# One VectorE compare for the plain one-hot rows of two gate batches

**Trace summary.** How to read it: one execution, slowest core, us unless ns; L and a number is a source line. 1 busy time by engine, 2 the same in 40 slices (tenths; PEclk the granted TensorE clock), 3 DMA queues, 4 the chain that set the end, 5 groups by cost and what they waited for, 6 DMA issues and landing times.

```text
span 2644.6 us, 44294 instructions
## 1 busy us (share of the span) xinstructions
PE 2529.0 (96%) x14328; PEld 2222.0 (84%) x14328; DVE 1970.4 (75%) x3589; ACT 1288.2 (49%) x1917; POOL 744.9 (28%) x754
## 2 busy tenths in 40 slices
PE   7889997999989999999999999899998999999998
PEld 5779976898889897888888888789897888888887
DVE  6868757787668998567777777678997577777776
ACT  4755547665543165444444444573165544444443
POOL 0300004000000100245555555230101255555554
PEclk9989999999999999999999999999999999999999
DMA  5145651556544413666666666434424666666664
GB/s 194 58 136 181 199 148 36 164 179 202 170 152 160 152 57 106 211 185 190 190 190 190 190 190 183 143 109 155 130 62 127 208 189 190 191 189 191 190 191 143
DMA packets 169936, 424.66 MB, mean 161 GB/s; under 512 B 13373, under 2 KB 65981, under 8 KB 169070
## 3 DMA queue, kind: packets, MB, share of 16 engines
q1 hardware_dynamic: 166832, 418.86, 52.0%
q10 hardware_dynamic: 3006, 4.49, 0.5%
HBM read 420.11 MB, written 3.18 MB: 160 GB/s over the span
## 4 chain that ended last, share of the span: by engine, by line
PE 86%; DVE 7%; ACT 3%; issue 2%; DMA 1%; DVEq 0%; POOL 0%; ACTq 0%; SPq 0%; POOLq 0%
PE PS L467 18%; PE PS L468 18%; PE PS L469 18%; PE PS L731 13%; PE PS L813 8%; PE PS L733 7%; PE PS L841 3%; DVE oh L2221 1%; DVE lo L1512 1%; ACT arena L1078 1%; PE PS L788 1%; PE PS L640 0%; DVE arena L1931 0%; DVE oh L2218 0%; DVE arena L1720 0%
## 5 line engine op out<-in xcount | busy, mean ns | idle before, releaser
L1512 DVE TENSOR_TENSOR lo<-raw,hi 128x1024 fp32r<-128x1024 f32 x716 | 1061.2, 1508 | 501.9 <-ACT hi L979 500.8
L979 ACT ACTIVATE hi<-raw 128x1024 fp32r<-128x1024 f32 x716 | 747.2, 1053 | 302.1 <-PE PS L469 285.7
L467 PE MATMUL PS<-hi,Ah 128*128 128x512 f32 x1024 | 403.0, 394 | 11.2 <-DVE lo L1512 7.1
L468 PE MATMUL PS<-lo,Ah 128*128 128x512 f32 x1024 | 402.6, 393 | 0.0
L469 PE MATMUL PS<-hi,Al 128*128 128x512 f32 x1024 | 400.1, 391 | 0.0
L731 PE MATMUL PS<-xx,hi 128*128 128x512 f32 x1504 | 371.4, 389 | 0.0
L731 PEld LDWEIGHTS PS<-xx,hi 128*128 128x128 f32 x1504 | 282.3, 188 | 58.6
L467 PE MATMUL PS<-xx,hi 128*128 128x256 f32 x1152 | 328.2, 285 | 2.6 <-DVE xx L1560 2.6
L468 PE MATMUL PS<-xx,hi 128*128 128x256 f32 x1152 | 327.1, 284 | 0.0
L469 PE MATMUL PS<-xx,lo 128*128 128x256 f32 x1152 | 326.9, 284 | 0.0
L1417 ACT ACTIVATE gl<-gl 128x256 f32<-128x256 f32 x188 | 78.7, 418 | 483.2 <-DVE gl L2264 483.2
(11 more groups left out here) (247 smaller groups left out, 3566.5 us busy)
## 6 DMA issues: line engine op xcount, KB each, us to landing
raw<-in_peer_u SPq DMA_DIRECT2D x256, 512.0 KB, 3.6
raw<-in_peer_v SPq DMA_DIRECT2D x256, 512.0 KB, 4.4
raw<-in_ffn_w_up SPq DMA_DIRECT2D x88, 512.0 KB, 3.7
raw<-in_ffn_w_down SPq DMA_DIRECT2D x44, 512.0 KB, 4.2
raw<-in_peer_w_q SPq DMA_DIRECT2D x32, 512.0 KB, 4.6
raw<-in_da_w_qkv SPq DMA_DIRECT2D x24, 512.0 KB, 4.4
raw<-in_conv_w_in SPq DMA_DIRECT2D x24, 512.0 KB, 3.8
raw<-in_attn_w_qkv SPq DMA_DIRECT2D x12, 512.0 KB, 4.4
```

The costliest lines, as they stand in the source:

```text
L467: pe.matmul(o, ah, bh, start=start, stop=False)
L468: pe.matmul(o, ah, bl, start=False, stop=False)
L979: cp.activation(hi[:, s, 0:size], raw[:, s, 0:size], ACT.Copy).then_inc(hi_made, 1)
L1512: V.tensor_tensor(lo[:, s, 0:size], raw[:, s, 0:size], hi[:, s, 0:size].bitcast(F32), ALU.subtract).then_inc(lo_made, 1)
```

**Starting point.**

| what | value |
|---|---|
| time, median of three runs | 2646.3 us (2646.14 to 2647.9) |
| span of the profiled execution | 2644.6 us |
| TensorE busy | 2529.0 us, 96% |
| VectorE busy | 1970.4 us, 75% |
| VectorE on the tile `oh`, window 923 to 1075 us | 104.27 us in 320 instructions |
| VectorE on the tile `oh`, window 1866 to 2012 us | 104.44 us in 320 instructions |

**Computes.**

```python
sv, si = lax.top_k(sc, PEER_TOPK)                      # 16 best keys of each half
...
top_v, pos = lax.top_k(cand, PEER_TOPK)                # 16 best pairs
idx = jnp.take_along_axis(cidx, pos, axis=-1)          # first * 128 + second
g = jax.nn.softmax(top_v, axis=-1)
...
def expert_block(args):                                # xc tokens, ic experts, gc weights
    u = jnp.take(u_tab, ic, axis=0)
    h = jnp.einsum("cd,ced->ce", xc, u)
    a = gc.astype(xc.dtype) * jax.nn.gelu(h, approximate=False)
    return jnp.einsum("ce,ced->cd", a, jnp.take(v_tab, ic, axis=0))
```

**Patch.** The plain rows of batches b and b + 1 are made together, at every even b, by one compare of 2 x 4 x 128 = 1024 columns that raises the semaphore `hot_made` by 2. Before it VectorE waits until the matmuls of batch b - 3 are done; before the change it waited for batch b - 4 ahead of batch b. The weighted rows are made as before. TensorE waits for one more count ahead of an even batch.

```diff
@@ -836,7 +836,7 @@
                         pe.wait_ge(S("dense_read"), 64 * layer + b - 3)
                     bank_free[bk] = [(S("dense_read"), 64 * layer + b + 1)]
                     aux_free.append(bank_free[bk])
-                    pe.wait_ge(S("hot_made"), 5 * (64 * layer + b + 1))
+                    pe.wait_ge(S("hot_made"), 5 * (64 * layer + b + 1) + 1 - b % 2)
                     for k in range(4):
                         i = pe.matmul(PS[:, bk, k * P:(k + 1) * P], oh[:, b % HOTS, 0, k * P:(k + 1) * P],
                                       oh[:, b % HOTS, 1, k * P:(k + 1) * P], start=True, stop=True)
@@ -2205,17 +2205,18 @@
                     V.tensor_copy(dst, PS[:, 4 + (n - 1) % 4, 0:w]).then_inc(S("sel_turned"), 1)
                 dve.wait_ge(S("sel_turned"), 2 * layer + 2)
                 n0 = aux_at[(wq, "dense")]
-                iota4 = iota.unsqueeze(1).to_broadcast([P, 4, P])
+                iota8 = iota.unsqueeze(1).unsqueeze(1).to_broadcast([P, 2, 4, P])
 
                 hot = S("hot_made")
 
                 def batch(b, ex=0):
-                    if b >= HOTS:
-
-                        dve.wait_ge(aux_full, n0 + b - HOTS + 1 + ex)
-                    first = oh[:, b % HOTS, 1, :].rearrange("p (t i) -> p t i", t=4)
-                    chosen = selT[:, 1, bass.ds(4 * b + 4 * ex, 4)].unsqueeze(2).to_broadcast([P, 4, P])
-                    V.tensor_tensor(first, iota4, chosen, ALU.is_equal).then_inc(hot, 1)
+                    if b >= HOTS and b % 2 == 0:
+                        dve.wait_ge(aux_full, n0 + b - HOTS + 2 + ex)
+                    if b % 2 == 0:
+                        first = oh[:, b % HOTS:b % HOTS + 2, 1, :].rearrange("p c (t i) -> p c t i", t=4)
+                        chosen = (selT[:, 1, bass.ds(4 * b + 4 * ex, 8)].rearrange("p (c t) -> p c t", c=2)
+                                  .unsqueeze(3).to_broadcast([P, 2, 4, P]))
+                        V.tensor_tensor(first, iota8, chosen, ALU.is_equal).then_inc(hot, 2)
                     for k in range(4):
                         t = 4 * b + k + 4 * ex
                         V.tensor_scalar(oh[:, b % HOTS, 0, k * P:(k + 1) * P], iota, selT[:, 0, bass.ds(t, 1)],
```

**After the run.** Change in run time: +0.68%.

The kernel took 2664.77 us (median of four runs, 2661.35 to 2666.57) against 2646.22 us before. The ratio is 1.0068 with a 95% interval of 1.0055 to 1.0082, or 14.6 to 21.7 us slower. The profiled execution has a span of 2659.6 us, 15.0 us more than before; at 2661.35 us it was the shortest of the four runs.

The account below looks back on a forecast made before the run. VectorE was taken to bound the gates stages, at 8.15 us against 8.14 on TensorE. Waits of 13 us after even batches plus 1 us after odd ones, less 5 us saved, made 9 us slower: 2655 us, range 2649 to 2661.

Parts of the forecast that it names:

- VectorE sets the end of the gates stage, so what it waits for is paid in full: Gates stage of each expert layer: VectorE sets the end, 8.15 us against TensorE's 8.14; nearly all loss passed on.
- One compare for two saves 0.08 us per pair, 5 us in all: Compares in the gates stages: one holds VectorE 1.14 us where two took 1.22, in 64 pairs about 5 us saved.
- Long waits where a lead block follows an even batch, ten in all: Gates stages, after batches 2, 12, 28, 38 and 44: VectorE has 4.20 us of work, TensorE needs 5.34 us.
- Each of these waits is 1.3 us, 13 us in all: Lead blocks after even batches: VectorE stands about 1.1 us, 1.3 with two handovers, ten times in both layers, 13 us.
- After odd batches the sums are nearly even, 1 us in all: Lead blocks after odd batches in the gates stages: VectorE's and TensorE's times nearly equal, 1 us allowed.
- The strongest way to the other side: Gates stages: TensorE far enough ahead that buffers are free at every pair, only 5 us saved, 2641 us; no own chance.

**Why the direction was right and the size was not.**

A pair is two batches of four tokens whose plain one-hot rows one VectorE compare now makes; a lead block is 16 other matmuls that TensorE runs between two batches.

The main cause of the slower time is that a pair may start only when both of its buffers have been read, which leaves VectorE one batch less ahead of TensorE. The compare then stood 19.7 us in 22 waits for TensorE, where it had stood 0.7 us before. With a third pair of plain buffers under the same wide compare the waits were gone and the kernel took 2643.0 us, against 2664.8 with the change and 2646.4 before (the median of 19 runs). With the narrow compares of before and the pair's wait alone, the compare stood 11.4 us and the kernel took 2659.7 us.

The prediction was 2655 us, slower, in a range of 2649 to 2661 us. Its steps, one by one:

- *VectorE sets the end of the gates stage, so what it waits for is paid in full.* Right. Its time in the two stages rose by 16.4 us from trace to trace, and the measured times followed it within about 2 us in every run. With the pair's wait alone 12.5 us more in the stages gave 13.3 us more time, with the change and its lead blocks behind odd batches 5.6 us more gave 6.2, and with the third pair of buffers 5.3 us less gave 3.4; the trace of that kernel lost 3.8 us again behind the second stage.
- *One compare for two saves 0.08 us per pair, 5 us in all.* Nearly right. The 1024-column compare lasted 1.224 us where 1.22 was estimated, and a pair took 3.19 us instead of 3.26, so about 0.065 us in 64 pairs or 4.2 us. The Trainium skill, in "Perfetto Trace Analysis", section "Optimizing Scalar/DVE Operations", gives about 60 ns of overhead for each VectorE operation on SBUF and says that grouping into larger operations can help where the engine is saturated. The trace agrees on the figure, with 65 ns for the one operation that each pair saves, but the grouping paid only with the third pair of buffers.
- *Long waits where a lead block follows an even batch, ten in all.* Right in mechanism and place: with the five blocks put behind odd batches the kernel took 2652.6 us, and no wait was over 0.56 us.
- *Each of these waits is 1.3 us, 13 us in all.* This is the step that failed first, a term of the sum that was mis-sized: the waits measured 1.56 to 1.79 us and sum to 16.1 us. The forecast priced both batches of the round trip at 0.94 us, the mean within a row of five. But TensorE stands idle when the first one arrives (0.78 us in the timeline of the changed kernel), and a batch then took 1.13 us. The two handovers, 0.14 and 0.15 us, came to 0.29 us where 0.2 had been allowed.
- *After odd batches the sums are nearly even, 1 us in all.* Mis-sized too. From an odd batch's writes VectorE has two pairs of work, 6.38 us. TensorE took 0.14 us to start, 1.13 for that batch, 3.46 for the lead block, 1.80 for two more batches, and 0.14 until the compare started, 6.67 us. That makes 0.29 us, and the trace shows 0.29 to 0.31 us at all twelve places, 3.6 us in all. A sum that comes out nearly even is a term to be measured as finely as the large ones, because it occurs as often.
- *What the sum left out.* Back to back, the next VectorE instruction starts some 0.08 us before the one ahead of it ends (the weighted writes at 943.88 us, where the compare ends at 943.97). A wait gives up that overlap as well: in 22 waits about 1.8 us.

With these sizes the sum is 16.1 + 3.6 + 1.8 - 4.2, less 0.8 us for the one wait of before, or 16.5 us, against 16.4 us in the traces. The medians differ by 18.5 us. The 2 us between are inside the interval of the ratio (14.6 to 21.7 us), and no trace places them: the one trace of the changed kernel is of its shortest run.

The strongest way to the other side, that the buffers are free at every pair and the kernel takes 2641 us, did not come about with four buffers. With the third pair it did, at 2643.0 us.

**What to carry to other kernels.**

An operation that fills two buffers of a ring at once also needs two to be free at once. So before merging, add the round trip from the last write, through whatever the reader does in between, to the release of the second buffer, and compare it with the producer's own work until then. If the merge is wanted, give the merged part its own deeper ring: here 4 KB per partition turned 18.5 us lost into 3.4 us gained. In a balanced pair of engines take the durations of such a round trip from a moment when the reader stands idle, not from the mean of a full row.

**What the runs showed of the hardware.**

- Four 128 x 128 products on 32-bit data took TensorE 0.91 us behind other matmuls, counted from the end of the one ahead, and 1.13 us after it had stood idle for 0.78 us.
- A wait costs VectorE more than the idle time that the profile lists: in the changed kernel 1.58 us of idle behind a lead block delayed the compare at 950.78 us by 1.66 us, because without the wait it would have started 3.19 us after the compare before it, at 949.12, and so 0.08 us ahead of the end of the last write.
- The duration of the compare followed a straight line through two other shapes: 417 ns for 256 columns and 684 for 512 gave 1.22 us for 1024, and it took 1.224.
